# Selected and local attention: two heads per unit on the two row halves, both key groups unrolled

## The diff under test

The loop over the key groups is unrolled into one list of 16 rows: the query tiles of group 0 upwards, then those of group 1 downwards. A unit is now two heads of one query tile, and its two branches are handled as two half units with scores, maxima and exponentials of their own. Scores are 64 deep: head 0 of the pair reads partitions 0 to 63 of queries and keys, head 1 partitions 64 to 127, each into its own half of `ps_s`. From query tile 4 on, both branches use the same columns of `ps_s`, one after the other. No operand is staged. Scores before and after the exponential have two buffers each. A chunk to transpose is two key tiles of two heads; there are three PSUM buffers for chunks, every third chunk is copied out by VectorE, and the transposes back of a row's output are a chunk as well. GpSimd adds the scaled outputs onto `o_tok`.

```diff
-        pr = spare[:, 0:MOST * P]
...
-        vs_st = m.sb("vs_st", [P, NT, HD])
-        vw_st = m.sb("vw_st", [P, NT, HD])
...
+        sc, pr = (sc_a, sc_b), (pr_a, pr_b)
+        pT = m.sb("pT", [P, 2 * MOST, R, P])
...
-        ps_s = m.ps("ps_s", [P, S])
-        ps_w = m.ps("ps_w", [P, S])
-        ps_t = m.ps("ps_t", [P, 2, 512])
+        ps_s = m.ps("ps_s", [P, 2, S])
+        ps_t = m.ps("ps_t", [P, TS, 512])
...
+        rows = [(0, i) for i in range(NT)] + [(1, i) for i in range(NT - 1, -1, -1)]
+        NR = len(rows)
+        units = [(n, p) for n in range(NR) for p in range(2)]
...
+        def on_dve(c):
+            return chunks[c][0] is None or (c % TS == TS - 1)
...
+        def columns(u, b):
+            i = rows[units[u][0]][1]
+            a = 512 * b if i < 4 else 0
+            return a, a + count(i, b) * P
...
+            def add(n):
+                g, i = rows[n]
+                o = keep["o_tok"][:, i, g * 256:(g + 1) * 256].rearrange("p (r d) -> p r d", r=R)
+                pool.wait_ge(scaled_done, n + 1)
+                pool.tensor_tensor(o, o, scaled[:, n % 2, :, 0, :], ALU.add).then_inc(added, 1)
+                pool.wait_ge(added, 2 * n + 1)
+                pool.tensor_tensor(o, o, scaled[:, n % 2, :, 1, :], ALU.add).then_inc(added, 1)
...
+            def scores(u, b):
+                n, p = units[u]
+                g, i = rows[n]
+                if read_before(u, b):
+                    pe.wait_ge(sc_read, read_before(u, b))
+                lo, hi = columns(u, b)
+                key = (keep["ksT"], keep["kwT"])[b]
+                for a in range(lo, hi, 512):
+                    e = min(a + 512, hi)
+                    k0 = first_key(i)[b] * P + a - lo
+                    for hh in range(2):
+                        h = slice(hh * HD, (hh + 1) * HD)
+                        x = pe.matmul(ps_s[:, hh, a:e], keep["qbT"][h, 2 * g + p, i * P:(i + 1) * P], key[h, g, k0:k0 + e - a],
+                                      start=True, stop=True)
                 x.then_inc(sc_done, 1)
...
+            def place(c):
+                if c >= TS:
+                    pe.wait_ge(*copied[c - TS])
...
+                for b in range(2):
+                    if u + 1 < len(units):
+                        scores(u + 1, b)
+                    pe.wait_ge(e_done, 2 * u + b + 1)
+                    for j, c in enumerate(of_sub[u, b]):
+                        transposes(c)
...
+                            values(n - 1, some)
+                if p == 1 and n:
+                    back(n - 1)
...
+                    for c in of_sub[u, b]:
+                        if not on_dve(c):
+                            out, src = copy_chunk(act, c)
+                            act.activation(out, src, ACT.Copy).then_inc(t_act, 1)
+                    if u + 1 < len(units):
+                        exps(u + 1, b)
+                    if p == 1 and b == 0 and n:
+                        copy_out(n - 1)
...
+                for b in range(2):
+                    if u + 1 < len(units):
+                        masked_max(u + 1, b)
+                    for c in of_sub[u, b]:
+                        if on_dve(c):
+                            out, src = copy_chunk(dve, c)
+                            dve.tensor_copy(out, src).then_inc(t_dve, 1)
+                if p == 1 and n:
+                    combine(n - 1)
```

More of the change, by code:

```diff
@@ L843, in stage_selected @@
         MOST = 13
+        TS = 3
         win = m.sb("win", [P, 5 * P])
-        q_st = keep["kaT"]
-        ks_st, kw_st = keep["kcT"][:, 0, :], keep["kcT"][:, 1, :]
         mask = keep["vcT"]
         spare = keep["va"][:, :, :].rearrange("p a b -> p (a b)")
-        pr = spare[:, 0:MOST * P]
-        oT = spare[:, MOST * P:MOST * P + 512]
-        vs_st = m.sb("vs_st", [P, NT, HD])
-        vw_st = m.sb("vw_st", [P, NT, HD])
[L854 to L861, removed]
+        pr_b = spare[:, 0:2 * MOST * P].rearrange("p (h k) -> p h k", h=2)
+        oT = spare[:, 2 * MOST * P:2 * MOST * P + 512]
+        sc_a = keep["kaT"][:, :, :].rearrange("p a b -> p (a b)")[:, 0:2 * MOST * P].rearrange("p (h k) -> p h k", h=2)
+        sc_b = m.sb("sc", [P, 2, MOST * P])
+        pr_a = m.sb("pr", [P, 2, MOST * P])
+        sc, pr = (sc_a, sc_b), (pr_a, pr_b)
+        pT = m.sb("pT", [P, 2 * MOST, R, P])
+        scaled = m.sb("scaled", [P, 2, R, 2, HD])
+        mx = m.sb("mx", [P, 2, 2, 2])
+        nmx = m.sb("nmx", [P, 2, 2, 2])
         nothing = m.sb("nothing", [P, 1])
@@ L885, in stage_selected @@
-        DSTEP = N + 4 * NT
-        block = ctx.enter_context(nc.Block())
+        (c_in, mask_done, sc_done, sc_read, nmx_done, e_done, t_done, t_act, t_dve, o_done, ot_done, scaled_done, added, dve_step) = (
+            m.sem(n) for n in
+            "c_in mask_done sc_done sc_read nmx_done e_done t_done t_act t_dve o_done ot_done scaled_done added dve_step".split())
+        rows = [(0, i) for i in range(NT)] + [(1, i) for i in range(NT - 1, -1, -1)]
+        NR = len(rows)
+        units = [(n, p) for n in range(NR) for p in range(2)]
@@ new lines, in first_key, with count, at @@
+        def first_key(i):
+            return (0, max(0, i - 4))
+        def count(i, b):
+            return i + 1 - first_key(i)[b]
+        def at(i, b):
+            return 0 if b == 0 else i + 1
+        chunks, of_sub, back_of = [], {}, {}
+        for u, (n, p) in enumerate(units):
+            for b in range(2):
+                of_sub[u, b] = []
+                for k in range(0, count(rows[n][1], b), 2):
+                    of_sub[u, b].append(len(chunks))
+                    chunks.append((u, b, k, min(2, count(rows[n][1], b) - k)))
+                if p == 1 and b == 1 and n:
+                    back_of[n - 1] = len(chunks)
+                    chunks.append((None, n - 1, 0, 0))
@@ new lines, in stage_selected, with slots @@
+        back_of[NR - 1] = len(chunks)
+        chunks.append((None, NR - 1, 0, 0))
+        def on_dve(c):
+            return chunks[c][0] is None or (c % TS == TS - 1)
+        copied = {}
+        tally = [0, 0]
+        for c in range(len(chunks)):
+            tally[on_dve(c)] += 1
+            copied[c] = ((t_act, t_dve)[on_dve(c)], tally[on_dve(c)])
+        block = ctx.enter_context(nc.Block())
+        def slots(u, b):
+            i = rows[units[u][0]][1]
+            return {0, 1} if i >= 4 else {b}
@@ L888, in _, with read_before @@
+        subs = [(u, b) for u in range(len(units)) for b in range(2)]
+        def read_before(u, b):
+            me = 2 * u + b
+            past = [s for s in range(me) if slots(*subs[s]) & slots(u, b)]
+            return past[-1] + 1 if past else 0
+        def columns(u, b):
+            i = rows[units[u][0]][1]
+            a = 512 * b if i < 4 else 0
+            return a, a + count(i, b) * P
         @block.sync
@@ L893, in _, with blocks @@
         def _(pool):
[L894 to L897, removed]
             pool.wait_ge(c_in, 16)
[L899 to L914, removed]
+            def blocks(x):
+                return x.rearrange("p (b l) -> p b l", l=64)
@@ new lines, in masks @@
+            def masks(n):
+                g, i = rows[n]
+                w = i * P
+                if n >= 2:
+                    pool.wait_ge(sc_read, 4 * (n - 1))
+                x = pool.tensor_tensor(blocks(mask[:, n % 2, w:w + P]), keep["sel"][:, g, i, w // 64:w // 64 + 2].unsqueeze(2).to_broadcast([P, 2, 64]),
+                                       blocks(win[:, 4 * P:5 * P]), ALU.add)
+                if i:
+                    x = pool.tensor_copy(blocks(mask[:, n % 2, 0:w]), keep["sel"][:, g, i, 0:w // 64].unsqueeze(2).to_broadcast([P, w // 64, 64]))
+                x.then_inc(mask_done, 1)
@@ new lines, in add @@
+            def add(n):
[5 more added lines that the diff above has]
+                pool.tensor_tensor(o, o, scaled[:, n % 2, :, 1, :], ALU.add).then_inc(added, 1)
+            masks(0)
+            masks(1)
+            for n in range(NR):
+                if n + 2 < NR:
+                    masks(n + 2)
+                if n:
+                    add(n - 1)
@@ L916, in _ @@
+            add(NR - 1)
         @block.tensor
         def _(pe):
[L918 to L930, removed]
-                x.then_inc(sc_done, 1)
@@ L933, in transposes @@
[L933 to L937, removed]
-                x.then_inc(t_done, 1)
[L940 to L953, removed]
-                    x.then_inc(o_done, 1)
@@ L956, in ready @@
[L956 to L994, removed]
+            def scores(u, b):
+                n, p = units[u]
+                g, i = rows[n]
+                if read_before(u, b):
[9 more added lines that the diff above has]
+                                      start=True, stop=True)
+                x.then_inc(sc_done, 1)
@@ new lines, in place, with transposes @@
+            def place(c):
+                if c >= TS:
+                    pe.wait_ge(*copied[c - TS])
```

(196 more changed lines are left out.)

## The program it belongs to

```python
s_s = jnp.einsum('bgrqd,bgqnld->bgrqnl', q_blk, k_sel) * scale
...
p_s = masked_softmax(s_s.reshape(B, G, R, Q_BLOCK, n_top * SLC_LEN), m_s)
...
o_s = jnp.einsum('bgrqnl,bgqnld->bgrqd', p_s, v_sel)
...
m_w = (kp[None, :] <= t[:, None]) & (kp[None, :] > t[:, None] - WINDOW) & (kp[None, :] >= 0)
s_w = jnp.einsum('bgrqd,bgkd->bgrqk', q_blk, k_w) * scale
p_w = masked_softmax(s_w, m_w)
o_w = jnp.einsum('bgrqk,bgkd->bgrqd', p_w.astype(dt), v_w)
return g_blk[..., 0:1] * o_c + g_blk[..., 1:2] * o_s + g_blk[..., 2:3] * o_w
```

## The kernel as it stood

| | |
|---|---|
| time, median of 3 runs | 3831.79 us (3828.36 to 3839.88) |
| span of the profiled execution | 3827.2 us |
| TensorE busy | 3433.7 us (90%) |
| VectorE busy | 1336.2 us (35%) |
| ScalarE busy | 778.6 us (20%) |
| GpSimd busy | 321.5 us (8%) |
| TensorE score products on `sel_ps_s` | 82.9 us, 192 records |
| first instruction of `stage_selected` | 721.5 us after the start |
| first transpose of the output projection | 1048.7 us after the start |

### One profiled run, no edit

One profiled execution on the slowest core, in us unless ns is written; L12 is line 12 of the kernel. 1 busy time (PEld: TensorE's weight loads), 2 busy tenths in 40 slices (PEclk: granted clock), 3 DMA queues, 4 the chain that ended last, 5 costly groups with the idle time before them and its releaser, 6 DMA issues. The chain is left out here.

```text
span 3827.2 us, 35603 instructions
## 1 busy us (share of the span) xinstructions
PE 3433.7 (90%) x11337; PEld 1814.1 (47%) x11337; DVE 1336.2 (35%) x2912; ACT 778.6 (20%) x1545; POOL 321.5 (8%) x450
## 2 busy tenths in 40 slices
PE   8998997797998999999997895299989999999967
PEld 4445444554445545454453343284455544544523
DVE  0024776643333512221121572742254221211216
ACT  1014773365500111111110011110001111111100
POOL 0011001000000001001012300000000010100105
PEclk9999998698997999999998898669999999999988
DMA  3014201000033199999996714121033999999937
GB/s 112 30 36 161 110 0 54 4 1 1 9 116 135 76 350 365 369 367 371 366 368 241 284 42 34 10 98 42 26 140 126 345 366 371 365 370 365 368 142 316
DMA packets 175619, 713.11 MB, mean 186 GB/s; under 512 B 35029, under 2 KB 50069, under 8 KB 125205
## 3 DMA queue, kind: packets, MB, share of 16 engines
q1 hardware_dynamic: 141572, 592.45, 42.6%
q0 software_dynamic: 33936, 119.29, 8.6%
HBM read 597.91 MB, written 109.58 MB: 185 GB/s over the span
## 5 line engine op out<-in xcount | busy, mean ns | idle before, releaser
L1596 PE MATMUL m1e_ps_gu<-m_w,m1e_xT 128*128 128x512 f32 x1024 | 461.7, 594 | 0.0
L1596 PE MATMUL m0e_ps_gu<-m_w,m0e_xT 128*128 128x512 f32 x1024 | 461.7, 594 | 0.0
L1596 PEld LDWEIGHTS m0e_ps_gu<-m_w,m0e_xT 128*128 128x128 f32 x1024 | 186.3, 192 | 185.0 <-issue 185.0
L1596 PEld LDWEIGHTS m1e_ps_gu<-m_w,m1e_xT 128*128 128x128 f32 x1024 | 186.3, 192 | 185.0 <-issue 185.0
L1619 PE MATMUL m1e_ps_y<-m_w,m1e_aT 128*128 128x512 f32 x512 | 230.3, 593 | 0.9 <-DVE m1e_aT L1695 0.9
L1619 PE MATMUL m0e_ps_y<-m_w,m0e_aT 128*128 128x512 f32 x512 | 230.3, 593 | 0.9 <-DVE m0e_aT L1695 0.9
L1215 POOL DMA_INDIRECT m_work<-h,m_idx x128 | 128.1, 1001 | 937.9 <-DVE m_idx L1212 892.4
L287 PE MATMUL proj_ps_mm<-proj_w,proj_xT 128*128 128x512 f32 (+1 forms) x512 | 198.8, 544 | 0.0
L1619 PEld LDWEIGHTS m0e_ps_y<-m_w,m0e_aT 128*128 128x128 f32 x512 | 97.4, 190 | 122.8 <-issue 122.8
L1619 PEld LDWEIGHTS m1e_ps_y<-m_w,m1e_aT 128*128 128x128 f32 x512 | 97.4, 190 | 122.8 <-issue 122.8
L287 PEld LDWEIGHTS proj_ps_mm<-proj_w,proj_xT 128*128 128x128 f32 x512 | 95.8, 191 | 90.1 <-issue 85.0
(11 more groups left out here) (520 smaller groups left out, 4935.5 us busy)
## 6 DMA issues: line engine op xcount, KB each, us to landing
m_w<-in_l_w_gate SPq DMA_DIRECT2D x129, 1024.0 KB, 7.0
m_w<-in_l_w_up SPq DMA_DIRECT2D x129, 1024.0 KB, 11.2
m_w<-in_l_w_down SPq DMA_DIRECT2D x129, 1024.0 KB, 13.4
expert_rows<-m0e_yo SPq DMA_DIRECT2D x64, 512.0 KB, 13.9
expert_rows<-m1e_yo SPq DMA_DIRECT2D x64, 512.0 KB, 14.1
expert_rows<-sb_zeros SPq DMA_DIRECT2D x48, 512.0 KB, 5.5
proj_w<-in_l_w_in SPq DMA_DIRECT2D x5, 2048.0 KB, 7.7
m_acc<-h SPq DMA_DIRECT2D x16, 512.0 KB, 7.1
```

The lines of the kernel that those rows point to most:

```text
L1596: x = pe.matmul(ps_gu[:, s % 2, :], xT[:, s % 2, c, :], M.gu(s, c), start=(c == 0), stop=(c == KC - 1))
```

## A guess before measuring

The prediction took TensorE to bound the large query tiles of the attention stage. Its terms, 57 + 15 + 10 + 10 = 92 us off 3,832 us, gave 3740 us, 8 in 10 between 3712 and 3785.

## Measured

Change in run time: -2.4%.

The changed kernel takes 3743.14 us (median of 4 runs, 3723.80 to 3752.66) against 3830.07 us for the kernel before (median of 4). The ratio is 0.9756, with a 95% interval of 0.9723 to 0.9789: 87 us less by the medians.

What follows compares the result with a forecast made beforehand.

Steps and rivals of the forecast that it cites:

- TensorE bounds the stage: Selected and local attention: TensorE, busy 98 of 104 us at full clock, bounds the large query tiles; small ones partly latency.
- The overlap of the row halves, 57 us: Score products: two 64-deep heads on row halves start together, scores fall from 57 to 28 us per group, saving 57 us.
- No staging, 15 us: Stage start: removing the staging takes off most of the 18.7 us the first scores waited, about 15 us.
- A third chunk buffer and a third of the copies on VectorE, 10 us: Transposes: a third buffer and a third of the copies on VectorE save another 10 us of waits.
- One pipeline through both groups, the last tile small, no second cold start, 10 us: Between key groups and at the end: saves drain and refill, second cold clock, most of the last drain, about 10 us.
- The fallback of the forecast: Score products: if only the overlap of the row halves fails, the kernel's time is near 3795 us.
- The slow case that the forecast feared: Scores: no overlap, and the shared buffer lines up both branches' steps; about 3860 us, chance of slower 0.03.

## Looking back

### Why the prediction was right, and which of its terms were not

The forecast was 3740 us (3712 to 3785), and 3743.14 us was measured. The main cause of the gain is that the two 64-deep score products of a head pair, on partitions 0 to 63 and 64 to 127, run in TensorE's array at the same time. Where both heads were put on one row half, and nothing else changed, the stage took 307.7 us in place of 242.6; with that done only for the query tiles from 4 on, 281.1 us. The stage had taken 327.2 us before. Eight score records of 512 columns took 1.99 us with two row halves and 3.70 us with one.

- **TensorE bounds the stage.** Right. It was busy 98 of 104 us before and 102 of 104 in the same stretch after. Moving VectorE's third of the copies to ScalarE, so that ScalarE was busy 69 of 90 us in place of 60, did not lengthen the stage.
- **The overlap of the row halves, 57 us.** Right in mechanism, and right in size where the clock was full: 39.6 us were worked out for the query tiles from 4 on, at 0.43 us per slot of 512 columns, and 38.5 us were measured. Scaled to all tiles that is about 55 us, an estimate. The run without the overlap in any tile lost more, 65.1 us, and in its trace the clock also stayed at the lower level for some 24 us longer at the start of the stage; by the medians of the whole kernel it lost 53.7 us. The forecast took the overlap over from the value products on two column halves, which the trace before showed starting together, a pair every 0.43 us, and gave 57 us as its chief risk. The Trainium skill, "TensorE: Matmul & The Clock Gate", section "Part 3: Packing small matmuls", says that matmuls on distinct row groups run concurrently; the 1.99 us against 3.70 us agree.
- **No staging, 15 us.** Too large by 4 us. The kernel before with the loop unrolled and only the queries still staged had a stage 11.0 us shorter. The forecast counted nearly all of the 18.7 us that the first score products waited, and that kernel keeps the part that is for the queries.
- **A third chunk buffer and a third of the copies on VectorE, 10 us.** The term that was most over-sized: the stage of the changed kernel is 3.5 us shorter than with two buffers and all copies on ScalarE. The buffer alone was worth 6.3 us, measured with all copies on ScalarE (one trace each, which does not resolve 2 or 3 us). Sharing the copies was worth nothing: without it the stage was 2.8 us shorter. The Trainium skill, "TensorEngine Tiling (Array Packing)", section "PSUM Bottleneck", says that copying out of PSUM may become the bottleneck after a fourfold speedup of TensorE, and to use both engines for it. Here, with the score products sped up about twofold, it had not: ScalarE alone kept up at 69 of 90 us.
- **One pipeline through both groups, the last tile small, no second cold start, 10 us.** Not isolated by a run. The stage gave 84.6 us; with 11.0 for the staging, 3.5 for buffer and copies and 55 to 65 for the overlap taken off, 5 to 15 us are left for this term and for whatever else the change did (two heads per unit, a second buffer for the scores, the additions on GpSimd). The order of group 1's tiles alone was worth nothing: ascending, with the largest last, the stage was 3.1 us shorter. What the break between the groups can cost is seen in the kernel with the loop unrolled and the break kept: there TensorE was idle for 7.7 of 22 us, and 12.1 us of its work ran at a granted clock of 0.50, so the break costs at most some 14 us, an estimate from those figures.

The stage gave 84.6 us where 92 were forecast; the medians differ by 87. The two terms that can be measured directly came out 10.5 us too large (15 and 10 forecast, 11.0 and 3.5 measured), and the overlap and the pipeline together gave 3 us more than their 67. How those 70 us divide between the two stays open, because the one run without any overlap also had the longer low clock. Each term was taken out from one side only, so they need not add up exactly.

The fallback of the forecast, 3795 us if only the overlap fails, can be held against the kernel with both heads on one row half: 3796.85 us, with that longer low clock in its profiled run. The slow case that the forecast feared, in which the shared score buffer also makes the branches wait for each other (3860 us), did not show there.

### What to carry to other kernels

Where a product contracts over 64 partitions, put two independent ones on the two row halves and issue them next to each other; here that took 55 to 65 of 85 us, while the removal of loops and copies around them took 11. Count score slots, not busy time, when an engine's records overlap. Before copies are moved to another engine, look whether the one that has them is short of time in that stage: at 69 of 90 us busy ScalarE was not, and a third buffer was worth more than the sharing.

### What the runs showed of the hardware

- The granted clock rose from 0.50 to full at about 735 us in the changed kernel and at about 759 us with both heads on one row half, although TensorE was busy 30.00 of 30 us there at the lower level. Counted from the start of the stage that is 16 and 39 us; in the traces of the six other kernels it was 12 to 22 us. Why the one rise was so late is not shown.
- The same thing happens in stages that the change doesn't touch. From the last product of the output projection to the first expert product, equal work took 167.6 us at a mean clock of 0.86 in the kernel before and 156.0 us at 0.95 in the changed one. Between the state-space stage and the second experts it was 154.5 us in the changed kernel and 167.5 us in the one with all copies on ScalarE. Of the eight kernels' traces, six have one of these two stretches some 12 us longer than the rest; the changed kernel's and that of the kernel with one row half from query tile 4 on have neither and their profiled executions are the fastest or nearly the fastest of their runs. Such steps are of the size of the spread of one kernel's runs (3723.8 to 3752.7 us), so changes of a few us are better read from the stage than from the time.
- Two products on one row half cost their slots and no more: 3.70 us for eight records, less than 0.47 us for each.
